# First transfers reordered over two DMA queues, and queries computed on 106 rows, in an eight-core encoder layer

### Which function is being tuned?

```python
h = rmsnorm(x, g_mix)                      # D_MODEL = 1024
z = h @ w_in                               # [pool u 512 | q 512 | k 512 | v 512 | gate 8]
logf = log_sigmoid(z[..., 2048:] + b_f)
o_fox = fox_attention(q, k_all, v_all, ...)   # 8 heads x 64, decay by cumulative logf
o_pool = pool_mixer(u, pool_hist, ...)        # trailing windows 2/4/8/16
x = x + concat([o_pool, o_fox]) @ w_o
mk, mv = rmsnorm(mem, g_mkv) @ w_mk, ... @ w_mv   # 256 memory tokens
x = x + memory_attention(rmsnorm(x, g_xq) @ w_mq, mk, mv) @ w_mo
up = rmsnorm(x, g_ffn) @ w_up              # [a | b], 2816 each
x = x + (silu(causal_conv3(a)) * b) @ w_down
y = rmsnorm(x, g_final)
```

### What was edited?

- SyncE's queue begins with the first half of unit 0. The factors `g_mix` are no longer sent with the gate weights ahead of it, but stand in front of x in the same array; the gate weights `wf` come behind all of x.
- ScalarE's queue sends `g_mix` with all of x's block 0 as one transfer (before: block 0 in two, of 256 and 320 columns), and then blocks 1 and 2, which SyncE's queue sent before.
- VectorE computes `wf_gain` after the splits of x, not first.
- `qs` is zeroed by GpSimd among the first instructions, and has a place of its own; before, GpSimd zeroed it behind the last queries and its copies of the keys.
- The queries are computed, scaled, stored and turned on the same 106 rows as the pooling input, and the 76 are taken from the turned result. One column of the norm's statistics falls away with that.

```diff
-COL_STATS = ((3, 3 * P), (4, 4 * P), (5, MAIN0), (6, U0))
+COL_STATS = ((3, 3 * P), (4, 4 * P), (5, U0))
-FIRST = 2 * P
+FIRST, FIRST_BLOCKS = 2 * P, 3
...
+        qs = place("qs", [P, PAIRS, 2 * MS_])
...
-        x_raw = place("x_raw", [P, KT, T])
+        x_all = place("x_all", [P, KT + KT * T])
+        g_mix, x_raw = x_all[:, 0:KT], x_all[:, KT:].rearrange("p (k t) -> p k t", k=KT)
...
-        q_tok = place("q_tok", [M, DPOOL])
+        q_tok = place("q_tok", [UN, DPOOL])
...
         def _(sp):
 
-            sp.dma_start(first_cst[:], d_gain).then_inc(first_cst_landed, 16)
-            for i in range(4):
-                if i > 0:
-                    sp.dma_start(x_raw[:, 2 * i, :], d_x[:, 2 * i, :]).then_inc(x_landed[2 * i], 16)
-                if i == 0:
-                    sp.dma_start(w_raw[0][:, 0:512], d_stream[0][:, 0:512]).then_inc(first_landed, 16)
-                    sp.dma_start(w_raw[0][:, 512:], d_stream[0][:, 512:]).then_inc(weight_landed[0], 16)
-                else:
-                    sp.dma_start(w_raw[i][:], d_stream[i]).then_inc(weight_landed[i], 16)
-                sp.dma_start(x_raw[:, 2 * i + 1, :], d_x[:, 2 * i + 1, :]).then_inc(x_landed[2 * i + 1], 16)
+            sp.dma_start(w_raw[0][:, 0:512], d_stream[0][:, 0:512]).then_inc(first_landed, 16)
+            sp.dma_start(w_raw[0][:, 512:], d_stream[0][:, 512:]).then_inc(weight_landed[0], 16)
+            for i in range(1, 4):
+                sp.dma_start(w_raw[i][:], d_stream[i]).then_inc(weight_landed[i], 16)
+                for k in (2 * i, 2 * i + 1):
+                    if k >= FIRST_BLOCKS:
+                        sp.dma_start(x_raw[:, k, :], d_x[:, x_block(k)]).then_inc(x_landed[k], 16)
+            sp.dma_start(wf[:], d_gate).then_inc(gate_landed, 16)
...
+            nc.gpsimd.memset(qs[:], 0.0).then_inc(cleared, 1)
             nc.gpsimd.memset(ones_early[:], 1.0).then_inc(ones_ready, 1)
...
-            pool.wait_ge(weight_used, used("qu", KT - 1))
-            nc.gpsimd.memset(qs[:], 0.0).then_inc(cleared, 1)
...
             def queries(k):
-                products(UNIT["qu", k], [(ps[0:M, 4, :], HALVES[0], x_hi[:, k, main], x_lo[:, k, main], True, k == 0, k == KT - 1),
+                products(UNIT["qu", k], [(ps[0:UN, 4, :], HALVES[0], x_hi[:, k, wide], x_lo[:, k, wide], True, k == 0, k == KT - 1),
                                          (ps[0:UN, 5, :], HALVES[1], x_hi[:, k, wide], x_lo[:, k, wide], True, k == 0, k == KT - 1)])
...
-                ins = turn(ps[:, 0, j * M:j * M + M], q_tok[:, j * P:j * P + P], ident[0:M, 0:M])
+                ins = turn(ps[:, 0, j * UN:j * UN + UN], q_tok[:, j * P:j * P + P], ident[0:UN, 0:UN])
...
-        q_view = ps[:, 0, 0:PAIRS * M].rearrange("p (j m) -> p j m", j=PAIRS)
+        q_view = ps[:, 0, 0:PAIRS * UN].rearrange("p (j m) -> p j m", j=PAIRS)[:, :, HIST:HIST + M]
...
-            act.dma_start(x_raw[:, 0, 0:FIRST], d_x[:, 0, 0:FIRST]).then_inc(x_first_landed, 16)
-            act.dma_start(x_raw[:, 0, FIRST:], d_x[:, 0, FIRST:]).then_inc(x_landed[0], 16)
+            act.dma_start(x_all[:, 0:KT + T], d_x[:, 0:KT + T]).then_inc(x_landed[0], 16)
+            for k in range(1, FIRST_BLOCKS):
+                act.dma_start(x_raw[:, k, :], d_x[:, x_block(k)]).then_inc(x_landed[k], 16)
             act.wait_ge(cleared, 1)
             table_of(0, ACT.Sqrt)
-            act.wait_ge(first_cst_landed, 16)
             for k in range(KT):
                 rest = slice(0, T)
+                act.wait_ge(x_landed[k], 16)
                 if k == 0:
-                    act.wait_ge(x_first_landed, 16)
                     copy(x_hi[:, 0, 0:FIRST], x_raw[:, 0, 0:FIRST], g_mix[:, 0:1]).then_inc(x_hi_ready, 1)
                     rest = slice(FIRST, T)
-                act.wait_ge(x_landed[k], 16)
                 copy(x_hi[:, k, rest], x_raw[:, k, rest], g_mix[:, k:k + 1]).then_inc(x_hi_ready, 1)
...
-            copy(q_tok[:], ps[0:M, 4, :], col[0:M, 7:8]).then_inc(q_ready, 1)
-            copy(u_tok[0:UN, :], ps[0:UN, 5, :], col[0:UN, 6:7]).then_inc(u_ready, 1)
+            copy(q_tok[:], ps[0:UN, 4, :], col[0:UN, 7:8]).then_inc(q_ready, 1)
+            copy(u_tok[0:UN, :], ps[0:UN, 5, :], col[0:UN, 5:6]).then_inc(u_ready, 1)
...
-            dve.wait_ge(first_cst_landed, 16)
-            nc.vector.tensor_tensor(wf_gain[:], wf.rearrange("p (k h) -> p k h", k=KT), g_mix.unsqueeze(2).broadcast_to([P, KT, HEADS]),
-                                    ALU.mult).then_inc(wf_ready, 1)
             dve.wait_ge(first_landed, 16)
...
+            dve.wait_ge(gate_landed, 16)
+            nc.vector.tensor_tensor(wf_gain[:], wf[:].rearrange("p (k h) -> p k h", k=KT), g_mix.unsqueeze(2).broadcast_to([P, KT, HEADS]),
+                                    ALU.mult).then_inc(wf_ready, 1)
             dve.wait_ge(sq_ready, 2)
```

More of the change, by code:

```diff
@@ L198, in build @@
     d_stream = dram("stream", [NU, P, 1024], "ExternalInput")
-    d_x = dram("x_by_feature", [P, KT, T], "ExternalInput")
+    d_x = dram("x_by_feature", [P, KT + KT * T], "ExternalInput")
     d_own = dram("x_own", [P, PACKED], "ExternalInput")
     d_mem = dram("mem_by_feature", [P, KT, MEM], "ExternalInput")
-    d_gain = dram("g_mix", [P, KT + KT * HEADS], "ExternalInput")
+    d_gate = dram("w_gate", [P, KT * HEADS], "ExternalInput")
     d_hist = dram("state_pool", [HIST, DPOOL], "ExternalInput")
@@ L250, in const @@
             return cst[0:rows, CST[name]]
-        first_cst = place("first_cst", [P, KT + KT * HEADS])
-        g_mix, wf = first_cst[:, 0:KT], first_cst[:, KT:]
+        wf = place("w_gate_sb", [P, KT * HEADS])
         wf_gain = place("wf_gain", [P, KT, HEADS])
@@ L295, in build @@
         qp_lo = place("qp_lo", [P, HEADS, MP_], F32R)
-        qs = place("qs", [P, PAIRS, 2 * MS_])
         pts = place("pts", [P, CT, HEADS * MS_])
@@ L399, in build @@
         weight_hi_ready, weight_lo_ready, weight_used = sem("weight_hi_ready"), sem("weight_lo_ready"), sem("weight_used")
-        first_cst_landed, x_landed = sem("first_cst_landed"), [sem(f"x_landed{k}") for k in range(KT)]
+        gate_landed, x_landed = sem("gate_landed"), [sem(f"x_landed{k}") for k in range(KT)]
         conv_cst_landed, hist_landed = sem("conv_cst_landed"), sem("hist_landed")
@@ L406, in build @@
         picks_ready, wf_ready = sem("picks_ready"), sem("wf_ready")
-        x_first_landed = sem("x_first_landed")
         first_landed, first_hi_ready = sem("first_landed"), sem("first_hi_ready")
@@ L472, in key_bank, with x_block @@
             return 6 if j % 2 == 0 else 0
+        def x_block(k):
+            return slice(KT + k * T, KT + k * T + T)
         def x_hi_done(k):
@@ L747, in keys @@
                 products(UNIT["k", j], parts)
-            main, wide = slice(MAIN0, MAIN0 + M), slice(U0, U0 + UN)
+            wide = slice(U0, U0 + UN)
             def queries(k):
-                products(UNIT["qu", k], [(ps[0:M, 4, :], HALVES[0], x_hi[:, k, main], x_lo[:, k, main], True, k == 0, k == KT - 1),
+                products(UNIT["qu", k], [(ps[0:UN, 4, :], HALVES[0], x_hi[:, k, wide], x_lo[:, k, wide], True, k == 0, k == KT - 1),
                                          (ps[0:UN, 5, :], HALVES[1], x_hi[:, k, wide], x_lo[:, k, wide], True, k == 0, k == KT - 1)])
@@ L1233, in _ @@
             act.wait_ge(stats_done, 1)
-            nc.scalar.activation(col[:, PLAIN:7], ps[:, 6, 2 * TS + PLAIN:2 * TS + 7], ACT.Sqrt, bias=eps[:])
+            nc.scalar.activation(col[:, PLAIN:6], ps[:, 6, 2 * TS + PLAIN:2 * TS + 6], ACT.Sqrt, bias=eps[:])
             nc.scalar.activation(row[:, 0:TP], ps[:, 7, :], ACT.Sqrt, bias=eps[:])
@@ L1502, in _ @@
             dve.wait_ge(root_ready, 1)
-            nc.vector.reciprocal(col[:, PLAIN:7], col[:, PLAIN:7]).then_inc(col_rms_ready, 1)
+            nc.vector.reciprocal(col[:, PLAIN:6], col[:, PLAIN:6]).then_inc(col_rms_ready, 1)
             dve.wait_ge(col_rms_ready, 1)
@@ L1819, in lay_out @@
     g_fin = pack(np.broadcast_to(a["g_final"], (M, D)))
-    gains = np.concatenate([a["g_mix"][0].reshape(KT, P).T, w_in[:, 2048:].reshape(KT, P, HEADS).transpose(1, 0, 2).reshape(P, KT * HEADS)], 1)
+    g_mix, w_gate = a["g_mix"][0].reshape(KT, P).T, w_in[:, 2048:].reshape(KT, P, HEADS).transpose(1, 0, 2).reshape(P, KT * HEADS)
     cache_logf = np.ascontiguousarray(a["cache_fox_logf"][0, 0].T)
@@ L1860, in lay_out @@
         mem = np.roll(a["mem_prompt"][0], -OWN_MEM * c, axis=0)
-        maps.append({"stream": stream, "x_by_feature": by_feature(x_all), "x_own": pack(x_all[MAIN0:MAIN0 + M]),
-                     "mem_by_feature": by_feature(mem), "constants": own, "g_mix": np.ascontiguousarray(gains), "valid": np.ascontiguousarray(np.broadcast_to(valid, (HEADS, T))),
+        maps.append({"stream": stream, "x_by_feature": np.ascontiguousarray(np.concatenate([g_mix, by_feature(x_all).reshape(P, KT * T)], 1)), "x_own": pack(x_all[MAIN0:MAIN0 + M]),
```

(1 more changed line is left out.)

### What does the profiler show before the change?

The page is one execution under the profiler, slowest core; times in us unless marked ns, Lnnn a source line. Parts: engine busy times, 40 slices in busy tenths (PEclk is TensorE's granted clock), DMA queues, the critical chain, the costliest instruction groups (busy, mean ns, idle before and its releaser), DMA issues.

```text
span 288.0 us, 7022 instructions; the slowest of 8 cores (286.5 to 288.0 us)
## 1 busy us (share of the span) xinstructions
PE 273.6 (95%) x2705; PEld 172.2 (60%) x2705; DVE 132.4 (46%) x262; ACT 106.9 (37%) x200; POOL 33.8 (12%) x59
## 2 busy tenths in 40 slices
PE   0999999999988999999999999999999999999993
PEld 0777799889876898775354764345444344445531
DVE  0697999788747486820170232120325041230532
ACT  3576873764733757323073132122111001010122
POOL 3002001640765000100000000000000000000000
PEclk9999999999999999999999999999999999999999
DMA  6999982349699989559999999999999999999501
GB/s 128 292 333 328 328 317 85 118 122 276 184 284 343 288 260 319 178 160 275 321 324 336 344 336 320 317 339 326 328 338 330 299 339 329 317 349 332 208 2 55
DMA packets 22448, 77.82 MB, mean 270 GB/s; under 512 B 2882, under 2 KB 3394, under 8 KB 22160
## 3 DMA queue, kind: packets, MB, share of 16 engines
q1 hardware_dynamic: 21312, 75.05, 81.1%
q0 software_dynamic: 816, 2.03, 2.2%
q10 hardware_dynamic: 288, 0.30, 0.6%
HBM read 75.82 MB, written 1.55 MB: 269 GB/s over the span
## 4 chain that ended last, share of the span: by engine, by line
PE 87%; DVE 4%; issue 3%; ACT 2%; DMA 2%; POOL 1%; SPq 0%; DVEq 0%; ACTq 0%; POOLq 0%
PE ps L667 28%; PE ps L643 24%; PE ps L674 13%; PE ps L710 3%; PE ps L713 3%; PE ps L729 3%; DMA w_raw<-stream 2%; DVE w_lo L1455 2%; PE ps L692 1%; PE ps L1092 1%; ACT w_hi L1188 1%; PE ps L861 1%; PE ps L872 1%; PE ps L760 1%; PE ps L1033 1%
## 5 line engine op out<-in xcount | busy, mean ns | idle before, releaser
L667 PE MATMUL ps<-w_raw,xt 128*32 128x512 f32 (+1 forms) x448 | 56.4, 564 | 0.0
L1455 DVE TENSOR_TENSOR w_lo<-w_raw,w_hi 128x1024 fp32r<-128x1024 f32 x32 | 39.6, 1257 | 23.2 <-ACT w_hi L1188 22.9
L674 PE MATMUL ps<-w_raw,xt 128*32 128x256 f32 (+1 forms) x448 | 34.9, 364 | 0.0
L1188 ACT ACTIVATE w_hi<-w_raw 128x1024 fp32r<-128x1024 f32 (+1 forms) x32 | 32.3, 1037 | 5.4 <-DMA w_raw<-stream 4.3
L674 PEld LDWEIGHTS ps<-w_raw,xt 128*32 128x32 f32 x448 | 15.6, 110 | 27.1 <-issue 23.7
L667 PE MATMUL ps<-w_raw,hidden 128*32 128x512 f32 x176 | 22.0, 593 | 0.0
L667 PEld LDWEIGHTS ps<-w_raw,xt 128*32 128x32 f32 x448 | 14.4, 110 | 10.3 <-issue 3.1
L643 PE MATMUL ps<-x_split,w_hi 128*128 128x288 f32 x128 | 17.8, 296 | 0.0
L643 PEld LDWEIGHTS ps<-x_split,w_hi 128*128 128x128 f32 x128 | 17.4, 188 | 0.4
L1692 DVE TENSOR_TENSOR a_t<-a_t,cst 128x8 f32<-128x8 f32 (+1 forms) x12 | 1.5, 164 | 34.7 <-ACT a_t L1188 34.7
L643 PE MATMUL ps<-mem_hi,w_hi 128*128 128x256 f32 x64 | 16.1, 289 | 0.9 <-DVE mk L1572 0.9
(11 more groups left out here) (251 smaller groups left out, 449.1 us busy)
## 6 DMA issues: line engine op xcount, KB each, us to landing
w_raw<-stream SPq DMA_DIRECT2D x133, 512.0 KB, 17.1
x_raw<-x_by_feature SPq DMA_DIRECT2D x7, 288.0 KB, 9.9
cst<-constants SPq DMA_DIRECT2D x1, 1130.5 KB, 14.4
mem_raw<-mem_by_feature SPq DMA_DIRECT2D x1, 1024.0 KB, 18.9
w_raw<-stream SPq DMA_DIRECT2D x2, 256.0 KB, 5.7
x_own_sb<-x_own POOLq DMA_DIRECT2D x1, 384.0 KB, 8.2
g_fin<-g_final POOLq DMA_DIRECT2D x1, 384.0 KB, 8.5
conv_a<-ab POOLq DMA_DIRECT2D x5, 64.0 KB, 6.5
```

The costliest lines, as they stand in the source:

```text
L667: ins = mm(ps[quadrant(j), bank, 0:w], x[:, quadrant(j % 2)], w_raw[raw_slot(n)][:, o + j // 2 * w:o + j // 2 * w + w], start=first, stop= ...
L674: ins = mm(ps[quadrant(j), bank, 0:w // 2], x[:, FULL:ROOM], w_raw[raw_slot(n)][:, o + j * w // 2:o + (j + 1) * w // 2], start=first, stop ...
L1188: return nc.scalar.activation(out, x, ACT.Copy, scale=scale)
L1455: return nc.vector.tensor_tensor(out, x, f32(hi), ALU.subtract)
```

### How long did it take before?

| | |
|---|---|
| time, median of 2 runs | 289.21 us (288.57 to 289.85) |
| profiled execution: time, span of the slowest core | 289.58 us, 288.0 us |
| TensorE busy | 273.6 us (95%) |
| VectorE, ScalarE, GpSimd busy | 132.4, 106.9, 33.8 us |
| granted TensorE clock, by core | 0.994 to 0.998 |
| DMA | 77.82 MB, mean 270 GB/s |
| first matmul begins | 7.06 us |

### What happened to the run time?

The kernel needs nearly the same time, 0.23% more.

| | before | after |
|---|---|---|
| time, median | 289.32 us (34 runs) | 290.15 us (35 runs) |
| ratio after to before | | 1.0023, 95% interval 1.0012 to 1.0033 |
| profiled execution: span of the slowest core | 288.0 us | 287.6 us |
| first matmul, mean of the eight cores | 7.08 us | 6.94 us |
| VectorE's sums of squares begin, mean | 22.14 us | 22.93 us |

The kernel became slower by 0.7 us (0.0023 x 289.3 us). The single profiled execution after the change is not slower, as single executions spread by more than that, so the ratio decides. Where the time goes has to be read from means over the cores: the first matmul of a core begins anywhere from 6.1 to 8.2 us before and from 6.0 to 7.8 us after.

What follows compares the result with a forecast made beforehand. TensorE, busy 273.6 of 288.0 us, was taken as the bound. Gains of 0.3 us (start) and 0.9 us (wait) less 0.2 us (turns) gave 1.0 us off 289.21 us: 288.2 us, between 287.0 and 289.2 us.

Steps and rivals of the forecast that it cites:

- Both gains should reach the end: Later work dense on TensorE, so the start's 0.3 us and the memory-key wait's 0.9 us should both shorten the total.
- Weights and x both arrive 0.2 to 0.4 us earlier, I take 0.3 us: At the kernel's start: weights and x on two queues sharing the engines land earlier, a gain of 0.3 us.
- The 0.88 us wait for the memory keys should all go: TensorE's wait at 88.08 us: zeroing the sample queries' tile early moves ScalarE's chain forward and removes all 0.88 us.
- Four turns cost 0.2 us more, one small matmul falls away: Turning queries over 106 rows, not 76: about 0.64 us against 0.46, 0.2 us more; one statistics matmul goes, unpriced.
- The way to the other side that I named: At the start: x's blocks on ScalarE's queue take bandwidth from first weights, both land about 1 us later; about 289.9 us.

### Why was the prediction wrong?

The prediction was 288.2 us, 1.0 us faster than before. The change made the kernel slower, by a ratio of 1.0023 (1.0012 to 1.0033), 0.7 us.

**The main cause** is that the new transfers start VectorE's sums of squares later, 22.93 us in place of 22.14 us in the mean of the cores, and TensorE then waits for what VectorE makes from them. With only the transfers changed and the queries as before, the kernel took 290.86 against 289.62 us. Two things in the transfers make the delay.

The first is an address. The change puts the norm's factors, 32 bytes a row, ahead of x in the same array, so most of the rows from which x's blocks are read no longer begin at multiples of 256 bytes. With nothing changed but this shift, the old kernel took 290.16 us where it takes 289.66 us (ratio 1.0022, 1.0010 to 1.0034), x's last block landed at 20.56 us in place of 19.72 us, and the sums of squares began at 22.91 us and VectorE's last keys came as much later.

The second is the order: x's blocks 4 and 6 come behind 512 KB of weights each, which ScalarE splits only after these blocks although they land first, and x's last block after both. The sums then begin 3.1 to 3.2 us after x's last landing, otherwise 2.3 to 2.6 us.

Neither undone alone brought the gain: the whole change took a ratio of 1.0029 with only the old order and 1.001 (0.9991 to 1.0028) with only the alignment restored. With both undone it took 0.9983 (0.9968 to 0.9999), and so it did with block 0 alone on ScalarE's queue, x in its old order and aligned (0.9983, without the alignment 1.0015). The spans, averaged over all cores and executions, say it more sharply: 287.2 us before, 287.4 us for the whole change, 286.9 us with x aligned, 286.4 us with x aligned and in its old order. With only the queries' part of the change the span was 286.5 us, so with both undone nothing of the transfers' loss is left.

The Trainium skill, "DMA: Bandwidth & Descriptors", section "How a descriptor splits into AXI transactions", says that a read is cut at multiples of 256 bytes and that a start between them fetches bytes which are not used. By that rule, as an estimate, a row of 2,304 bytes takes 9 transactions from an aligned start and 10 from a shifted one. The traces agree in direction, as x lands later; they do not show the transactions themselves. The duration of a 2,304-byte packet hardly moved with the shift (mean 128 ns before, 131 ns with x shifted), and it was longer still, 136 to 139 ns, in the realigned kernels. So how the shift delays x is not shown, nor whether a multiple smaller than 256 bytes would do: only steps of 32 bytes and multiples of 256 were run.

**"Both gains should reach the end", the step that failed first.** TensorE is busy for 95% of the span. I took it to be the bound from its first matmul on, and put what the transfers do to VectorE at nothing. In the stretch to 81 us VectorE sets the time on most cores. From the sums of squares to its last keys VectorE takes 57.4 to 57.5 us on nearly every core, whatever TensorE's start (57.44 us before and 57.45 us after on core 0), and TensorE arrives ahead of it on most cores. On core 0 the first matmul came 1.3 us earlier after the change, and TensorE waited 1.45 us at the turn of the queries and 0.5 us at the statistics, where it had not waited at either. So the start's gain could count only as far as VectorE's chain also began earlier, and it began 0.8 us later in the mean.

**"Weights and x both arrive 0.2 to 0.4 us earlier, I take 0.3 us".** This is the gain that I took for the start. The first matmul came 0.14 us earlier in the mean of the cores (7.08 to 6.94 us), under half of that, and on three of the eight cores later. I looked only at the first landing and not at the last block of x, which sets VectorE. The gate weights' product, moved from VectorE's idle start into its full chain, adds 0.13 us there as well.

**"The 0.88 us wait for the memory keys should all go".** This is TensorE's wait behind GpSimd's late zeroing of the sample queries' tile `qs`. It went: it is 0 on every core after the change. 0.88 us was that of core 7, and the mean of the cores was 0.64 us. With only the early zeroing and the queries on 106 rows, the kernel took 288.70 against 289.62 us, a ratio of 0.9968 (0.9956 to 0.9981).

**"Four turns cost 0.2 us more, one small matmul falls away".** The turns took 0.56 us in place of 0.46 us, half the added time. The column of statistics that falls away, which I left unpriced, took 0.22 us on core 7: the group went from 8 instructions in 1.00 us to 6 in 0.78 us. So this item is a small gain and not a loss of 0.2 us.

**The way to the other side that I named**, first weights and x slowed by each other on two queues, was priced at 289.9 us, near the measured time, but by luck: the first matmul came earlier and not later, and with x aligned and in its old order the kernel took a ratio of 0.9983 with blocks 1 and 2 on the second queue, no more than with only block 0 there.

**Still open.** With x off its alignment, the old order gave nothing back (a mean span of 287.4 us with either order), though it gave 0.5 us with x aligned; why is not shown. The two kernels with both undone have the mean span of the kernel in which only the queries were changed, but their slowest core stands 1.2 to 1.3 us above that mean, against 0.7 us there, so their ratio is 0.9983 and not 0.9968. What makes the cores less equal was not looked into.

### What carries over to other kernels?

An engine that is busy for 95% of the span can still be waiting for another one's chain: before a gain at the start is counted, look for the next place where the bounding engine waits, and ask when that chain begins. When something small is packed ahead of a large array, pad it so that each row's reads keep their old alignment, and look at the row pitch as well as at the offset. When several engines take transfers in a fixed order, let them land in that order: a piece that lands early behind one that lands late has gained nothing. Where landings scatter by 2 us between cores, read such changes from the mean over all cores, not from the slowest one. Even that mean differed by 0.7 us between two executions with the same transfers; the spans of all timed executions, averaged over the cores, scattered by 0.1 us or less.

### What did the runs show that was not expected?

A shift of 32 bytes in the source of 2.4 MB of transfers, with nothing else changed, cost 0.5 us of 289.7 us (0.7 us in the mean of the cores). From 12 to 20 us the DMA rate was 4.6% lower (338 to 323 GB/s), although only the blocks of x were shifted, 1.1 of the 2.6 MB that landed there before. The rate is not a safe sign of it, as two kernels with x aligned had 324 and 325 GB/s in the same stretch.
